# The last down projection with its K tiles 6 to 21 as two passes of seven block products

## The diff under test

K tiles 0 to 5 keep the plain form, as two slots of three K tiles in each output half. Tiles 6 to 21 are done in two passes of eight tiles. In a pass the activations are four blocks (K half x batch) and the weights four quarters (K half x output half, 1 MB each), and seven products of 24 matmuls (2 token tiles x 4 K tiles x 3) replace the eight plain ones. VectorE makes four sums of activation blocks a pass, and two of the four weight sums; the other two are made by DMAs from GpSimd's queue that add a quarter from memory onto one already loaded. Products are copied within PSUM as seeds by ScalarE, and VectorE adds the results onto the residual. The high and low parts of the operands of a product are made anew for each. The residual is rearranged from memory to memory in 16 transfers of 128-byte runs right behind the loads of the weights of the first two blocks of the feed-forward, read back as `x_quads` ahead of the last plain slot, and transposed 128 partitions at a time. The two batches end one after the other, the second one first.

Buffers, the weights' and operands' roles, and the rearrangement:

```diff
 DCH = [(0, 8), (8, 7), (15, 7)]
-OCH = [(0, 4), (4, 4), (8, 4), (12, 4), (16, 3), (19, 3)]
+OCH = [(0, 3), (3, 3)]
...
+PK = sum(n for _, n in OCH)
+KH = 4
+PASSES = (FT - PK) // (2 * KH)
+STEPS = 7 * PASSES
+assert PK + 2 * KH * PASSES == FT
...
+    x_turned = nc.dram_tensor("x_turned", [P, 4, KT, TOK, 32], F32, kind="Internal")
...
-    gain_fin = sb("gain_fin", 199, [P, D_MODEL])
-    y_tok = sb("y_tok", 48, [P, TOK, D_MODEL])
-    x_tk = sb("x_tk", 64, [P, TOK, D_MODEL])
-    y_sq = sb("y_sq", 131, [P, 2 * CW])
...
+    gain_fin = sb("gain_fin", 203, [P, D_MODEL])
+    y_tok = sb("y_tok", 119, [P, TOK, D_MODEL])
+    x_quads = sb("x_quads", 135, [P, 4, KT, TOK, 32])
+    y_sq = sb("y_sq", 80, [P, 2 * CW])
+    y_ssq = sb("y_ssq", 115, [P, TOK, 2])
+    y_rms = sb("y_rms", 115.25, [P, TOK])
+
+    quarter = [sb(f"quarter{i}", kb, [P, KH, 2 * CW]) for i, kb in enumerate((48, 56, 64, 72, 0, 8))]
+    d_hi = [sb(f"d_hi{i}", 16 + 8 * i, [P, KH, 2 * CW], F32R) for i in range(2)]
+    d_lo = [sb(f"d_lo{i}", 32 + 8 * i, [P, KH, 2 * CW], F32R) for i in range(2)]
+    t_hi = [sb(f"t_hi{i}", kb, [P, KH, SEQ], F32R) for i, kb in enumerate((99, 107, 195))]
+    t_lo = [sb(f"t_lo{i}", kb, [P, KH, SEQ], F32R) for i, kb in enumerate((103, 111, 199))]
+    t_sum = [sb(f"t_sum{i}", 135 + 4 * i, [P, KH, SEQ]) for i in range(3)]
+    m5_t = sb("m5_t", 147, [P, 2, 2 * CW])
...
+    C11, C12, C21, M5 = (banks[:, i:i + 2, :] for i in (0, 2, 4, 6))
+
+    def held(p):
+
+
+        spare, b, c, e, d = 5, 1, 2, 3, 4
+        a = 0
+        for _ in range(p):
+            a, b, c, e, spare = b, e, a, spare, c
+        return [quarter[i] for i in (a, b, c, d, e)]
+
+    def weights_of(Q):
+        a, b, c, d, e = held(Q // 7)
+        return (a, e, a, d, b, d, c)[Q % 7]
+
+    def operand_of(Q):
+
+        k, q = PK + 2 * KH * (Q // 7), Q % 7
+        if q in (1, 2, 4, 6):
+            return t_sum[{1: 0, 2: 1, 4: 2, 6: 1}[q]][:, :, :]
+        return block_of_g(k + KH * (q > 0), int(q == 5))
+
+    def block_of_g(k, n):
+        return g_f32[:, k:k + KH, SEQ * n:SEQ * (n + 1)]
...
+                if (l, i) == (DEPTH - 1, 4):
+                    sp.wait_ge(spilled2, 16 * DEPTH)
+                    whole = x_spill2.ap().rearrange("p m (t c q) -> p m t c q", t=TOK, c=4)
+                    for a in range(4):
+                        for c in range(4):
+                            sp.dma_start(x_turned.ap()[32 * c:32 * c + 32, a], whole[32 * a:32 * a + 32, :, :, c, :])\
+                              .then_inc(x_turned_out, 16)
```

SyncE's loads:

```diff
-                for g in range(2):
-                    for c, (k0, n) in enumerate(OCH):
-                        s = S_D + 6 * g + c
-                        if s < S_D + 2:
-                            sp.wait_ge(s_add, 4 * (l * SZ + s - 2 - S_S) + 4)
-                            sp.wait_ge(s_lo, 4 * (l * SZ + s - 2 - S_S) + 4)
-                        else:
-                            sp.wait_ge(lo_vector, low_n(l, s - 2))
-                            sp.wait_ge(lo_pool, low_n(l, s - 2))
-                        sp.dma_start(raw[s % 2][:, 0:2 * n, :].rearrange("p (k two) c -> p k (two c)", two=2),
-                                     w_down[l].rearrange("(t p) c -> p t c", p=P)[:, k0:k0 + n, g * 2 * CW:(g + 1) * 2 * CW])\
-                          .then_inc(raw_in[s % 2], 16)
-                        if s == S_D + 3:
-                            reload()
-
-
-        sp.wait_ge(g_lo_ok, DEPTH * FT)
+                wd = w_down[l].rearrange("(t p) c -> p t c", p=P)
+                for n in range(4):
+                    g, (k0, m) = n // 2, OCH[n % 2]
+                    s = S_D + n
+                    if n == 3:
+                        sp.wait_ge(block_done, 7 * DEPTH * SZ)
+                        sp.wait_ge(gated_ok, DEPTH * FSLOT * 2)
+                        sp.wait_ge(x_turned_out, 16 * 16)
+                        sp.dma_start(x_quads[:, :, :, :, :], x_turned.ap()).then_inc(x_quads_in, 16)
+                    if n < 2:
+                        sp.wait_ge(s_add, 4 * (l * SZ + s - 2 - S_S) + 4)
+                        sp.wait_ge(s_lo, 4 * (l * SZ + s - 2 - S_S) + 4)
+                    else:
+                        sp.wait_ge(lo_vector, low_n(l, s - 2))
+                        sp.wait_ge(lo_pool, low_n(l, s - 2))
+                    sp.dma_start(raw[s % 2][:, 0:2 * m, :].rearrange("p (k two) c -> p k (two c)", two=2),
+                                 wd[:, k0:k0 + m, g * 2 * CW:(g + 1) * 2 * CW]).then_inc(raw_in[s % 2], 16)
+                for p in range(PASSES):
+                    for i, (role, kh, out) in enumerate(((4, 1, 1), (1, 0, 1), (0, 0, 0), (2, 1, 1), (3, 1, 0))):
+                        if p == 0 and i == 4:
+                            sp.wait_ge(lo_vector, low_n(l, S_D + 2))
+                            sp.wait_ge(lo_pool, low_n(l, S_D + 2))
+                        if p == 1 and i == 0:
+                            sp.wait_ge(lo_vector, low_n(l, S_D + 3))
+                            sp.wait_ge(lo_pool, low_n(l, S_D + 3))
+                        if p and i == 1:
+                            sp.wait_ge(d_lo_ok, 2 * (7 * (p - 1) + 2))
+                            sp.wait_ge(d_sum_ok, 2 * (p - 1) + 1)
+                        if p and i == 2:
+                            sp.wait_ge(d_lo_ok, 2 * (7 * (p - 1) + 5))
+                        if p and i == 3:
+                            sp.wait_ge(d_sum_ok, 2 * (p - 1) + 2)
+                        if p and i == 4:
+                            sp.wait_ge(d_lo_ok, 2 * (7 * (p - 1) + 6))
+                        k = PK + 2 * KH * p + KH * kh
+                        sp.dma_start(held(p)[role][:, :, :], wd[:, k:k + KH, out * 2 * CW:(out + 1) * 2 * CW])\
+                          .then_inc(quarter_in[p][i], 16)
+
+
         sp.dma_start(gain_fin[:, :], g_final.partition_broadcast(P)).then_inc(gain_in, 16)
         sp.wait_ge(spilled, 16 * DEPTH)
         sp.wait_ge(spilled2, 16 * DEPTH)
-        for t in range(TOK):
-            for part in range(2):
-                sp.wait_ge(y_ok[part], t + 1)
+        for n, t in enumerate((2, 3, 0, 1)):
+            sp.wait_ge(y_ok[0], n + 1)
+            if t < 2:
+                sp.wait_ge(y_ok[1], t + 1)
             y = (y_prompt, y_sample)[t // 2]
             sp.dma_start(y[0, (t % 2) * P:(t % 2 + 1) * P, :], y_tok[:, t, :]).then_inc(y_out, 16)
         sp.wait_ge(y_out, 16 * TOK)
```

GpSimd:

```diff
-            split(S_D)
+            split(S_D, n=DCH[0][1] if l < DEPTH - 1 else 2 * OCH[0][1])
             split(S_D + 1, n=DCH[1][1] if l < DEPTH - 1 else 2 * OCH[1][1])
             if l == DEPTH - 1:
-                for n in range(2, 12):
-                    split(S_D + n, n=2 * OCH[n % 6][1])
+                for n in range(2, 4):
+                    split(S_D + n, n=2 * OCH[n % 2][1])
+                def add_quarter(p, n):
+                    pool.wait_ge(quarter_in[p][n], 16)
+                    k, out = PK + 2 * KH * p, 1 - n
+                    nc.gpsimd.dma_start(held(p)[(4, 1)[n]][:, :, :],
+                                        w_down[l].rearrange("(t p) c -> p t c", p=P)[:, k:k + KH, out * 2 * CW:(out + 1) * 2 * CW],
+                                        accum_op=ALU.add).then_inc(quarter_added[p][n], 16)
+
+                add_quarter(0, 0)
+                for Q in range(STEPS):
+                    src, w = weights_of(Q), Q % 2
+                    if Q == 1:
+                        add_quarter(0, 1)
+                    if Q == 4:
+                        add_quarter(1, 0)
+                    if Q == 5:
+                        add_quarter(1, 1)
+                    for part in range(2):
+                        ks = slice(2 * part, 2 * part + 2)
+                        pool.wait_ge(d_hi_ok, 2 * Q + part + 1)
+                        nc.gpsimd.tensor_tensor(d_lo[w][:, ks, :], src[:, ks, :], f32(d_hi[w][:, ks, :]), ALU.subtract)\
+                          .then_inc(d_lo_ok, 1)
```

ScalarE:

```diff
+        def quarter_hi(Q):
+
+            p, q, w = Q // 7, Q % 7, Q % 2
+            src = weights_of(Q)
+            if Q < 2:
+                sc.wait_ge(proj_done, proj_n(DEPTH - 1, S_D + 2 + Q, 1))
+            else:
+                sc.wait_ge(d_done, 2 * (Q - 1))
+            if q in (0, 3, 6):
+                i = {0: 2, 3: 4, 6: 3}[q]
+                sc.wait_ge(quarter_in[p][i], 16)
+            elif q in (1, 4):
+                sc.wait_ge(quarter_added[p][int(q == 4)], 16)
+            else:
+                sc.wait_ge(d_sum_ok, 2 * p + (1 if q == 2 else 2))
+            for part in range(2):
+                ks = slice(2 * part, 2 * part + 2)
+                nc.scalar.activation(d_hi[w][:, ks, :], src[:, ks, :], ACT.Copy).then_inc(d_hi_ok, 1)
+
+        def operand_high(Q):
+
+            p, q = Q // 7, Q % 7
+            if Q == 0:
+                sc.wait_ge(block_done, 7 * DEPTH * SZ)
+                sc.wait_ge(gated_ok, DEPTH * FSLOT * 2)
+            if Q >= 3:
```

(261 more changed lines are left out.)

41 lines of the change are left out of this document (12 added, 29 removed).

## The computation

```python
def conv_gated_mlp(h, w_up, conv_w, conv_b, w_down):
    ...
    a, b = jnp.split(conv, 2, axis=-1)
    return (jax.nn.gelu(a) * b) @ w_down          # (512 tokens, 2816) @ (2816, 1024)

def trunk(x, ...):
    for l in range(DEPTH):
        ...
        x = x + conv_gated_mlp(rmsnorm(x, g_ffn[l]), w_up[l], conv_w[l], conv_b[l], w_down[l])
    return rmsnorm(x, g_final)
```

## Where the time went without the edit

| | |
|---|---|
| time, median of 3 runs | 1683.23 us (1683.02 to 1683.39) |
| span of the profiled execution | 1681.6 us |
| PE busy | 1673.0 us, 99% |
| PEld busy | 1445.6 us, 86% |
| DVE busy | 1004.9 us, 60% |
| ACT busy | 832.6 us, 50% |
| POOL busy | 805.6 us, 48% |
| PE's share of the chain that ended last | 98% |

### One profiled run, no edit

How to read it: one execution, slowest core, us unless ns; L and a number is a source line. 1 busy time by engine, 2 the same in 40 slices (tenths; PEclk the granted TensorE clock), 3 DMA queues, 4 the chain that set the end, 5 groups by cost and what they waited for, 6 DMA issues and landing times.

```text
span 1681.6 us, 24045 instructions
## 1 busy us (share of the span) xinstructions
PE 1673.0 (99%) x8873; PEld 1445.6 (86%) x8873; DVE 1004.9 (60%) x1640; ACT 832.6 (50%) x1509; POOL 805.6 (48%) x808
## 2 busy tenths in 40 slices
PE   9999999999999999999999999999999999999998
PEld 7888888888888899988888888888888888999886
DVE  4778876533338967661246788755333489666642
ACT  4676754222245566662255667432223555667322
POOL 3444332433354788854344334334333547888432
PEclk9999999999999999999999999999999999999999
DMA  7422223233333333342352222322342423333422
GB/s 253 136 76 76 76 97 105 75 100 112 129 135 100 101 101 101 102 162 94 97 197 82 94 76 76 101 97 78 100 150 85 142 98 101 101 101 101 163 95 82
DMA packets 147319, 182.77 MB, mean 109 GB/s; under 512 B 3040, under 2 KB 130706, under 8 KB 146194
## 3 DMA queue, kind: packets, MB, share of 16 engines
q1 hardware_dynamic: 147090, 181.35, 32.6%
q10 hardware_dynamic: 128, 0.09, 0.0%
HBM read 170.92 MB, written 10.50 MB: 108 GB/s over the span
## 4 chain that ended last, share of the span: by engine, by line
PE 98%; ACT 0%; DVE 0%; POOL 0%; issue 0%; ACTq 0%; POOLq 0%
PE banks L1852 19%; PE banks L1853 19%; PE banks L1854 19%; PE banks L2088 6%; PE banks L2093 5%; PE banks L2089 5%; PE banks L1887 3%; PE banks L1888 3%; PE banks L1889 3%; PE banks L2167 2%; PE banks L2169 2%; PE banks L2168 2%; PE banks L1916 2%; PE banks L1943 2%; PE banks L2018 1%; PE banks L1927 1%
## 5 line engine op out<-in xcount | busy, mean ns | idle before, releaser
L630 POOL TENSOR_TENSOR w_lo<-raw,w_hi 128x256 fp32r<-128x256 f32 x636 | 514.2, 843 | 784.9 <-ACT w_hi L732 784.9
L1852 PE MATMUL banks<-xg_hi,w_hi 128*128 128x512 f32 x896 | 350.2, 391 | 0.0
L1853 PE MATMUL banks<-xg_lo,w_hi 128*128 128x512 f32 x896 | 349.1, 390 | 0.0
L1854 PE MATMUL banks<-xg_hi,w_lo 128*128 128x512 f32 x896 | 348.7, 389 | 0.0
L1279 DVE TENSOR_TENSOR w_lo<-raw,w_hi 128x768 fp32r<-128x768 f32 (+2 forms) x118 | 100.9, 855 | 175.0 <-ACT w_hi L731 174.8
L1854 PEld LDWEIGHTS banks<-xg_hi,w_lo 128*128 128x128 f32 x896 | 168.2, 188 | 35.5
L1852 PEld LDWEIGHTS banks<-xg_hi,w_hi 128*128 128x128 f32 x896 | 168.4, 188 | 33.8 <-issue 0.2
L1853 PEld LDWEIGHTS banks<-xg_lo,w_hi 128*128 128x128 f32 x896 | 168.4, 188 | 33.5 <-issue 0.2
L731 ACT ACTIVATE w_hi<-raw 128x768 fp32r<-128x768 f32 (+2 forms) x119 | 87.4, 735 | 173.4 <-PE banks L1854 87.9
L732 ACT ACTIVATE w_hi<-raw 128x1280 fp32r<-128x1280 f32 (+3 forms) x119 | 158.8, 1335 | 0.0
L673 POOL TENSOR_TENSOR a_lo<-raw,a_hi 128x1024 fp32r<-128x1024 f32 (+1 forms) x56 | 104.9, 1874 | 40.2 <-ACT a_hi L1042 40.2
(11 more groups left out here) (239 smaller groups left out, 3845.2 us busy)
## 6 DMA issues: line engine op xcount, KB each, us to landing
raw<-in_w_in SPq DMA_DIRECT2D x55, 1024.0 KB, 5.1
raw<-in_w_up SPq DMA_DIRECT2D x44, 1024.0 KB, 5.1
raw<-in_w_br SPq DMA_DIRECT2D x16, 1024.0 KB, 5.0
raw<-in_w_down SPq DMA_DIRECT2D x12, 1024.0 KB, 5.1
x_spill<-x_res SPq DMA_DIRECT2D x4, 2048.0 KB, 7.4
x_res<-x_spill SPq DMA_DIRECT2D x4, 2048.0 KB, 9.5
raw<-in_w_out SPq DMA_DIRECT2D x8, 1024.0 KB, 5.1
raw<-in_w_down SPq DMA_DIRECT2D x8, 896.0 KB, 4.7
```

Source lines behind the costliest of these rows:

```text
L630: last = nc.gpsimd.tensor_tensor(w_lo[p_][:, k, :], raw[p_][:, k, :], f32(w_hi[p_][:, k, :]), ALU.subtract)
L1852: nc.tensor.matmul(out, w_hi[w][:, k, cols], x_hi[:, a, :], start=first and k == 0, stop=False)
L1853: nc.tensor.matmul(out, w_hi[w][:, k, cols], x_lo[:, a, :], start=False, stop=False)
L1854: mm = nc.tensor.matmul(out, w_lo[w][:, k, cols], x_hi[:, a, :], start=False, stop=last and k == kt - 1)
```

## Measured

Change in run time: +1.7%.

The changed kernel takes 1712.47 us (median of 4 runs, 1710.12 to 1713.70) against 1683.31 us before: a ratio of 1.0173, 95% interval 1.0159 to 1.0187. It is 29 us slower, where 5.5 us less was forecast. The profiled execution took 1710.1 us, with a span of 1708.3 us.

A forecast was written before the change was run, and what follows sets the result against it. TensorE's matmuls in the last down projection were taken to set the time: 10.9 - 2 - 2 = 7 us gained, less 1.5 us for late quarters and the longer tail, giving 1677.8 us, range 1672 to 1691.

The forecast's parts named there:

- GpSimd 4.8 us of 5.4 us a product, 88% full: In each product of 24 matmuls, GpSimd makes two low halves of 1024 columns, 2.4 us each, fitting under the matmuls.
- ScalarE three casts: In each product's 5.4 us, ScalarE makes three casts of about 1.06 us, fitting under the matmuls.
- 2 us of stall: In the products, issuing four accumulating DMAs from GpSimd had no known price; 2 us of stall was allowed for it.
- The 48 matmuls fewer, 10.9 us: Last down projection: 480 matmuls instead of 528, at 0.227 us each, take 10.9 us off the path setting the end.
- VectorE's split: Stage start: VectorE awaits and transposes the residual and adds four banks before splitting the last plain slot; 2 us more.
- late quarters: Weight quarters loaded late, together with the longer tail at the end, were given 1.5 us of loss.
- The feared rearrangement: Block stage start: 16,384 residual runs on the weight queue; at 40 us TensorE stalls 15 us, time 1693 us; slower overall: 0.23.

## Looking back

### Why the prediction was wrong

**The main cause.** The kernel became 29 us slower because the change put VectorE operations with two SBUF inputs and GpSimd subtractions side by side in one stage, and the two exclude each other. In each of the two passes GpSimd's 14 subtractions need 33.5 us (2.39 us each) and VectorE's 15 operations with both inputs in SBUF need 20.3 us, 53.8 us in turn where TensorE needs 38.1 us. The fourteen products took 113.6 us for 76.0 us of matmuls. TensorE stood idle for some 28 us of the difference; the rest, some 9 us, is matmuls at the lower clock that followed the idle times. With GpSimd's subtractions left out the products took 76.0 us and the kernel 1675.5 us; with 28 GpSimd subtractions of 896 columns put beside it that nothing waits for, it took 1700.5 us. That pair isolates 25 of the 37 us between 1675.5 and 1712.5 us. The rest was not split: the changed kernel's subtractions are longer (1024 columns), and TensorE waits for them as well. The other way round, with GpSimd's subtractions kept and VectorE's two-input operations cut to 16 columns, it took 1684.5 us.

**What the sum does not tell.** 53.8 us a pass shows that the stage cannot keep TensorE's pace; it is not a model of its time. Where the two engines alternate, a pair takes 3.3 to 3.4 us instead of the 3.6 us of 2.39 and 1.21, and by the timelines one of the two was in such an operation for 94.4 of the 113.9 us of the stage. For 19.5 us neither was: 7.2 us of it in the last product, when their work was done, and 10.4 us in two stretches in which they had to wait for TensorE to get through a product that the lower clock had slowed. That 107.6 us for two passes comes near 113.6 us is partly luck.

**The rule, and where the traces differ from it.** The Trainium skill, page "SBUF — State Buffer", section "Who interferes with whom", has this as a rule: a VectorE instruction with two SBUF inputs contends with a GpSimd instruction that reads SBUF, because its second input comes over a port the two share, and the later of the two blocks until the other is through; with one input in PSUM it does not contend. The traces agree: the same instruction took 1.21 us with an input in PSUM, 3.3 to 3.4 us with both in SBUF beside GpSimd's subtractions, and 1.22 us with both in SBUF and no subtractions beside it. They differ in one thing: a blocked operation is not always let in after one instruction. In two of the experiments one waited much longer: 11.0 us through four subtractions of 1024 columns, and 12.3 us through eight pieces of 512 columns and more. In both, an accumulating DMA had been issued from GpSimd shortly before. The kernel without such DMAs had no wait over 3.5 us for 1024 columns; but the one whose subtractions nobody reads had all four of them and no wait over 3.2 us. What both long waits have in common is that GpSimd's operations overlap in the records: they start 2.4 us apart and last 3.2 to 3.4 us, or start 1.24 us apart and last 1.4 to 1.8 us, where nearly everywhere else one starts when the other ends, to within 0.1 us, or later. In the changed kernel the longest VectorE operation of 1024 columns, 4.92 us, also lies beside two that overlap, by 0.36 us. No run isolates that, so it stays open.

**The step that failed.** The prediction weighed each engine alone against the 5.4 us of a product: GpSimd 4.8 us of 5.4 us a product, 88% full, ScalarE three casts, and 2 us of stall for the rest. VectorE's part in the products was not counted at all, and the two engines' work was never added together. GpSimd's 2.4 us was right as the duration of one alone, and GpSimd alone does keep up: with VectorE's two-input operations cut to 16 columns its subtractions had a median of 2.40 us and the products ran at 5.44 us but for three early ones. The term that was missing is the cost of the two engines' blocking each other, 37 us (1712.5 less 1675.5), and not a size that was off by a little.

**It could be read in the trace before.** Three lines of one tile in the block stage of the kernel before:

```profile
L1595 DVE TENSOR_TENSOR s<-raw,banks x14: 670/677/678, 1402.9 to 1533.5; 128x512 f32<-128x512 f32 x14
L1598 DVE TENSOR_TENSOR s<-banks,raw x14: 691/692/693, 1404.2 to 1534.9; 128x512 f32<-128x512 f32 x14
L1600 DVE TENSOR_TENSOR s<-raw,s x14: 692/914/2821, 1404.9 to 1535.6; 128x512 f32<-128x512 f32 x14
```

The two with an input in PSUM spread by 8 ns at most; the one with both in SBUF goes from 692 to 2821 ns. In the old kernel most of VectorE's work beside GpSimd had an input in PSUM, so this cost little and the stage ran at TensorE's pace. The spread between minimum and maximum was the sign, and an estimate from means passes over it.

**The 48 matmuls fewer, 10.9 us, and the other losses.** Right in the main. With GpSimd's subtractions left out the kernel took 1675.5 us, 7.5 us less than the 1683.0 us of the kernel before beside it; the prediction's own sum was a gain of 5.5 us. The 3.4 us between 10.9 and 7.5 can be found in its trace: at the start of the stage TensorE waited 1.2 us for VectorE's split, where 2 us was taken, and from the last matmul's start to the end of the span it was 8.9 us for 6.7 before, 2.2 us more, where 1.5 us was taken for this and for late quarters. The 2 us of stall taken for the issues of the accumulating DMAs did not show: TensorE waited for nothing in the products there. But GpSimd had nothing else to do in that kernel, so beside its subtractions their price is not measured apart.

**The feared rearrangement.** What the prediction named as the strongest way to slower, 16 transfers of 128-byte runs on the queue of the weight loads, did not happen. They were issued from 1399.6 to 1415.2 us, kept the DMA engines 96% busy from 1400 to 1420 us, and TensorE had no idle time there. The prediction had put it at 20 to 30 us with 25 us free, and at 61 us by the mean price of a packet; it was in the lower part of that.

**The accumulating DMAs.** Their issue costs GpSimd 1.3 us each, and ScalarE waited 8.1 us at the start for the first quarter that one of them completes; but with all four left out the kernel took 1713.0 us. They are not the cause.

**The clock is a consequence.** After TensorE had idled for 8 us the next product took 8.4 us for 5.4: the granted clock was 0.50 (the lower level, 1.2 GHz) for its first 3.5 us and 0.75 on average over the rest. With GpSimd's subtractions left out TensorE never idled in the products, and the clock stayed at 1.00. This adds some 3 us to each of the two longest waits and some 3 us more after shorter ones, 9 us in all, and is inside the 37 us.

### What to carry to other kernels

Before moving work to VectorE and GpSimd at once, add up all GpSimd subtractions and all VectorE operations with two SBUF inputs in the stage: the sum, not each engine's share, must stay below TensorE's time. If it does not, the rows here point to giving VectorE's operations an input in PSUM, or taking GpSimd's part elsewhere; neither was tried in a whole kernel. Cutting GpSimd's operations in half shortened VectorE's usual wait and gained nothing in the one kernel that tried it (1711.4 us for 1712.5 us). In a trace, compare minimum and maximum of one VectorE form: a spread of 1 to 4 for a fixed shape was, in this kernel, a wait inside the duration, which no idle time shows.

### What the runs showed that was not expected

- A VectorE operation of 64 columns, 0.22 us alone, lasted 11.04 us beside four GpSimd subtractions; one of 1024 columns lasted 12.28 us beside pieces of 1.28 us. Taking turns would have given 2.6 and 2.5 us.
- Leaving out the four accumulating DMAs, and with them an 8.1 us wait of ScalarE, changed nothing (1713.0 us for 1712.5 us).
- 2 MB rearranged from memory to memory in runs of 128 bytes took no longer than some 16 us of issue and 20 us of busy DMA engines.
